# First quad of four fixed experts, sliced gate weights, a first projection by contraction slices, and down weights from GpSimd's queue

### What is the reference?

```python
# layer 0's mixer: GLU of a projection, a depthwise convolution of 31 taps, layer norm, output projection
# layer 1's mixer: attention with a shared latent key and value
h = h + out
h = h + hier_moe(rmsnorm(h, g_ffn[i]), w_group[i], b_group[i], w_inner[i], b_inner[i],
                 w_exp_gate[i], w_exp_up[i], w_exp_down[i])
h = ple_add(h, p[i], g_ple[i], w_ple_gate[i], b_ple_gate[i], w_ple_proj[i])
...
def hier_moe(u, ...):
    g_sel = jnp.argmax(g_logits, axis=-1).astype(jnp.int32)
    vals, idx = lax.top_k(in_sel, TOP_K)
    gate = jax.nn.softmax(vals, axis=-1) * g_w
    expert_id = g_sel[:, None] * EXPERTS_PER_GROUP + idx.astype(jnp.int32)
    return moe_experts(x, expert_id, gate, w1, w3, w2).reshape(shp)
...
    def expert_block(args):
        xblk, e = args
        hmid = jax.nn.silu(xblk @ w1[e]) * (xblk @ w3[e])
        return hmid @ w2[e]
...
def ple_add(h, p_i, g, w_gate, b_gate, w_proj):
    gate = jax.nn.sigmoid(rmsnorm(h, g) @ w_gate + b_gate)
    return h + gate * (p_i @ w_proj)
```

### What was edited?

Four experts are fixed instead of three, and those four are the first quad: their selection is made from the ranks alone, before the other experts' turns are worked out. The arithmetic of overflow turns moves into the experts' block, ahead of VectorE's first turn there, and the first expert's second dispatch moves behind its down product. The down weights of the experts at places 2 to 26 are issued by GpSimd; up weights and the first and last down weights stay with SyncE. The gate's weights come in four loads of 256 columns. In the convolution the input projection's weights come in eight slices of the contraction instead of four of columns; the first three output chunks are summed together, slice by slice, from unnormalised inputs and scaled afterwards; VectorE takes three tap chunks, TensorE five, and VectorE makes all diagonals. Scratch tiles share a room that a later tile uses.

```diff
-FIXED = UPS
+FIXED = 4
 DOUBLES = 4
-BEFORE, BETWEEN = 3, 5
+BEFORE, BETWEEN = 2, 5
...
-def load_conv_in(sp, s, io, q):
-
-    w = s.ring[:, :, :].rearrange("p a n -> p (a n)")[:, 0:DC * 2 * D].rearrange("p (k n) -> p k n", k=DC)
-    src = io["conv_w_in"][0].rearrange("(k p) n -> p k n", p=P)
-    for half in range(2):
-        a = half * D + 256 * q
-        sp.dma_start(w[:, :, a:a + 256], src[:, :, a:a + 256]).then_inc(s.win_in[q].sem, 16)
+def load_conv_in(sp, s, io, k):
+
+    w = s.ring[:, :, :].rearrange("p a n -> p (a n)")[:, 2 * D * k:2 * D * (k + 1)]
+    sp.dma_start(w, io["conv_w_in"][0, k * P:(k + 1) * P, :]).then_inc(s.win_in[k].sem, 16)
...
+        early = 3
+
+        def pair(m):
+            return 2 * m if m < early else 2 * ((m - early) % 2)
+
+        def lin(m):
+            return acc[:, DC - 1 - m, :]
+
+
+        dve_chunks, pe_chunks = [0, 3, 6], [1, 2, 4, 5, 7]
...
+                for k in range(16):
+                    pe.matmul(s.ps[:, 7, 0:P], s.ones[:], s.ones[:], start=True, stop=True)
+                for k in range(DC):
+                    own = (s.raw_act, s.raw_dve)[k % 2]
+                    pe.wait_ge(own.sem, own.at(k // 2 + 1))
+                    pe.wait_ge(s.win_in[k].sem, s.win_in[k].at(16))
+                    if k == 1:
+                        pe.wait_ge(s.taps_in.sem, s.taps_in.at(16))
+                        for n in range(DC + 2, len(first)):
+                            turn(pe, s, g0 + n, first[n][0])
+                    if k == 5:
+                        pe.wait_ge(s.turned_out_dve.sem, (g0 + len(first) + 1) // 2)
+                        pe.wait_ge(s.summed.sem, s.summed.at(DC - 1))
+                        pe.matmul(s.ps[:, 6, 0:T], s.ones[:], s.rstd[:], start=True, stop=True).then_inc(s.sums.sem, 1)
+                    for m in range(early):
+                        for half in range(2):
+                            a = half * D + m * P
+                            done = pe.matmul(s.ps[:, pair(m) + half, 0:T], w_in[:, k, a:a + P], raw[:, k, :],
+                                             start=(k == 0), stop=(k == DC - 1))
+                        if k == DC - 1:
+                            done.then_inc(s.conv_mm.sem, 1)
...
+                for c in range(1, DC):
+                    half = (s.squares_act, s.squares_dve)[c % 2]
+                    dve.wait_ge(half.sem, half.at(c // 2 + 1 - DC // 2))
+                    if c > 1:
+                        dve.wait_ge(s.summed.sem, s.summed.at(c - 1))
+                    V.tensor_tensor(s.rstd[:], s.rstd[:] if c > 1 else squares[:, 0, :], squares[:, c, :], ALU.add)\
+                        .then_inc(s.summed.sem, 1)
+                turned_copy(nc, dve, s, g0 + DC + 2, first[DC + 2][1])
+                dve.wait_ge(s.taps_moved.sem, s.taps_moved.at(1))
+                dve.wait_ge(s.const_in.sem, s.const_in.at(16))
+                for i in range(3):
+                    diagonal(i)
...
+                def scale(m):
+                    V.tensor_tensor(sig[:, m % 2, :], s.ps[:, pair(m) + 1, 0:T], s.rstd[:], ALU.mult)\
+                        .then_inc(s.scaled.sem, 1)
+                    V.tensor_tensor(lin(m), s.ps[:, pair(m), 0:T], s.rstd[:], ALU.mult).then_inc(s.scaled.sem, 1)
+
+                scale(0)
+                scale(1)
+                dve.wait_ge(s.scaled.sem, s.scaled.at(4))
                 gate(0)
-                gates_at = {(0, 14): 1, (1, 6): 2, (1, 28): 3, (2, 16): 4, (3, 2): 5, (3, 20): 6}
+                gate(1)
+                dve.wait_ge(s.conv_z.sem, s.conv_z.at(1))
+                scale(2)
+                dve.wait_ge(s.scaled.sem, s.scaled.at(6))
+                gate(2)
+                gates_at = {(0, 12): 3, (1, 2): 4, (1, 22): 5, (2, 0): 6, (2, 18): 7}
...
-                busy(pe, 12)
+                busy(pe, 2)
...
+                ranks = s.ps[:, 1, 0:3 * E].rearrange("p (t e) -> p t e", e=E)[:, :, 0:FIXED]
+                link(V.scalar_tensor_tensor(out=early[:], in0=col(s, "iota")[:, FIXED:2 * FIXED]
+                                            .rearrange("p (a e) -> p a e", a=1).broadcast_to([P, 3, FIXED]),
+                                            scalar=float(SLOT), in1=ranks, op0=ALU.mult, op1=ALU.add))
+                link(V.scalar_tensor_tensor(out=early[:], in0=ranks, scalar=float(SLOT), in1=early[:],
+                                            op0=ALU.is_lt, op1=ALU.mult))
+                for k in range(2):
+                    last = V.tensor_tensor(early_sum[:, k], A[:, k, :, 0:FIXED], early[:], ALU.mult)
+                link(last)
+                link(V.tensor_reduce(early_rel[:].rearrange("p (k t) -> p k t", k=2), early_sum[:], AX.X, ALU.add))
+                halves = select(nc, s, m.sel[:, :, P:WIDE], early_rel, 0, P)
+                link(next(halves))
+                next(halves).then_inc(s.sel_ready.sem, 1)
...
-                link(V.scalar_tensor_tensor(out=row[:], in0=beyond[:], scalar=float(SLOT * (TURNS + MAX_OVER)),
-                                            in1=slot[:], op0=ALU.mult, op1=ALU.add))
-                link(V.tensor_tensor(m.rel[:, 0:6], row[:].rearrange("p k t -> p (k t)"),
-                                     col(s, "group_at")[:, 0:1].broadcast_to([P, 6]), ALU.subtract))
-                halves = select(nc, s, m.sel[:, :, P:WIDE], m.rel, 0, P)
-                link(next(halves))
-                next(halves).then_inc(s.sel_ready.sem, 1)
...
-        def down_at(n):
-            return s.down_in[n % DOWNS].at(16 * (n // DOWNS + 1))
+        def on_pool(n):
+            return DOWNS <= n < CUT - 1
+
+        def down_ready(engine, n):
+            group = s.down_pool if on_pool(n) else s.down_in
+            loaded = len([q for q in range(n % DOWNS, n + 1, DOWNS) if on_pool(q) == on_pool(n)])
+            engine.wait_ge(group[n % DOWNS].sem, group[n % DOWNS].at(16 * loaded))
 
         def overflow(engine):
+            engine.wait_ge(s.placed.sem, s.placed.at(1))
...
+        def down_on(engine, p):
+            engine.wait_ge(s.down_done.sem, s.down_done.at(LAST[p - DOWNS] + 1))
+            e = expert_at(engine, p) if p >= FIXED else p
+            load_down(engine, s, io, p, e + layer * E, (s.down_pool if on_pool(p) else s.down_in)[p % DOWNS].sem)
+
         with nc.Block() as block:
+            @block.gpsimd
+            def _(pool):
+                for p in range(DOWNS, CUT - 1):
+                    down_on(pool, p)
...
                 def up(p):
                     sp.wait_ge(s.up_done.sem, s.up_done.at(LAST[p - UPS] + 1))
-                    load_up(sp, s, io, p, expert_at(sp, p) + layer * E, s.up_in[p % UPS].sem)
+                    e = expert_at(sp, p) if p >= FIXED else p
+                    load_up(sp, s, io, p, e + layer * E, s.up_in[p % UPS].sem)
 
                 def down(p):
-                    sp.wait_ge(s.down_done.sem, s.down_done.at(LAST[p - DOWNS] + 1))
-                    e = expert_at(sp, p) if p >= FIXED else p
-                    load_down(sp, s, io, p, e + layer * E, s.down_in[p % DOWNS].sem)
+                    down_on(sp, p)
 
                 for p in range(UPS, CUT):
                     up(p)
-                    down(p - 1)
...
-                    if fill_at(e) is not None:
+                    if e and fill_at(e) is not None:
...
                     expert_down(pe, s, down_view(s, p), hidT[:], 3 + e % 2).then_inc(s.down_done.sem, 1)
+                    if e == 0:
+                        dispatch(*fill_at(e))
...
-                choose(1)
+                cmp, nb, over_end, later_at = m.cmp, m.nb, m.over_end, m.later_at
+                tmp, shift, later, owner = m.tmp, m.shift, m.later, m.owner
+                link = chained(dve, s.dve)
+                link(V.tensor_tensor(cmp[:], m.counts[:].rearrange("p (e a) -> p e a", a=1).broadcast_to([P, E, 8]),
...
+                V.tensor_scalar(m.over[0:1, 0:1], over_end[0:1, E - 1:E], 0.0, None, ALU.add)\
+                    .then_inc(s.placed.sem, 1)
+                s.n_link = link.made[0]
...
+                    if e == 0:
+                        choose(1)
...
 def load_ple_gate(sp, s, io, layer):
-    sp.dma_start(ple_weights(s)[0], io["w_ple_gate"][layer].rearrange("(k p) n -> p k n", p=P)).then_inc(s.ple_in.sem, 16)
+    w, src = ple_weights(s)[0], io["w_ple_gate"][layer].rearrange("(k p) n -> p k n", p=P)
+    for q in range(4):
+        cols = slice(2 * P * q, 2 * P * (q + 1))
+        sp.dma_start(w[:, :, cols], src[:, :, cols]).then_inc(s.ple_in[q].sem, 16)
...
                 def gate_products(c):
+                    if c % 2 == 0:
+                        pe.wait_ge(s.ple_in[c // 2].sem, s.ple_in[c // 2].at(16))
```

More of the change, by code:

```diff
@@ L230, in setup_state @@
     s.wout_in = Count(ctx, nc, "wout_in")
-    s.ple_in = Count(ctx, nc, "ple_in")
+    s.ple_in = [Count(ctx, nc, f"ple_in{i}") for i in range(4)]
     s.ple_proj_in = Count(ctx, nc, "ple_proj_in")
@@ L267, in setup_state @@
```

(144 more changed lines are left out.)

153 lines of the change are left out of this document (52 added, 101 removed).

### What does the profiler show before the change?

One profiled execution on the slowest core, in us unless ns is written; L12 is line 12 of the kernel. 1 busy time (PEld: TensorE's weight loads), 2 busy tenths in 40 slices (PEclk: granted clock), 3 DMA queues, 4 the chain that ended last, 5 costly groups with the idle time before them and its releaser, 6 DMA issues. The chain is left out here.

```text
span 1467.6 us, 25425 instructions
## 1 busy us (share of the span) xinstructions
PE 1168.2 (80%) x10797; PEld 762.8 (52%) x10797; DVE 513.4 (35%) x1422; ACT 322.1 (22%) x835; POOL 25.0 (2%) x33
## 2 busy tenths in 40 slices
PE   8999896857849585889988887997876957857777
PEld 7767654534425342467665556664443534424346
DVE  4972612212222121354856551342122212212245
ACT  4573230101101010142233330231110101101133
POOL 0100000000000000001011100000000000000000
PEclk9999998978979787989979995998887978878899
DMA  9644299999999999983034425649999999999970
GB/s 266 209 192 186 115 400 427 426 427 427 426 427 426 427 423 425 422 274 115 1 138 150 166 74 226 251 188 427 427 426 427 427 426 427 426 427 426 425 293 30
DMA packets 61163, 464.11 MB, mean 316 GB/s; under 512 B 17532, under 2 KB 28825, under 8 KB 35422
## 3 DMA queue, kind: packets, MB, share of 16 engines
q1 hardware_dynamic: 58830, 442.95, 73.1%
q0 software_dynamic: 1792, 18.88, 3.5%
q10 hardware_dynamic: 416, 0.53, 0.1%
HBM read 460.80 MB, written 2.49 MB: 316 GB/s over the span
## 5 line engine op out<-in xcount | busy, mean ns | idle before, releaser
L983 PE MATMUL ps<-area,hiddenT 128*32 128x256 f32 x2304 | 191.0, 488 | 204.8 <-issue 201.7
L983 PEld LDWEIGHTS ps<-area,hiddenT 128*32 128x32 f32 x2304 | 89.7, 135 | 287.6 <-issue 261.3
L1691 DVE COPY y<-ps 32x256 f32<-32x256 f32 x140 | 58.3, 417 | 424.2 <-PE ps L983 423.0
L973 PE MATMUL ps<-area,uT 128*32 128x256 f32 x2560 | 161.5, 406 | 19.7 <-issue 8.9
L973 PEld LDWEIGHTS ps<-area,uT 128*32 128x32 f32 x2560 | 92.3, 118 | 85.4 <-issue 31.1
L1631 ACT COPY y<-ps 32x256 f32<-32x256 f32 x140 | 51.0, 364 | 382.4 <-PE ps L983 381.5
L1333 PE MATMUL ps<-sel,u_rows 128*128 128x256 f32 (+3 forms) x480 | 124.5, 386 | 0.2 <-DVE sel L1305 0.2
L973 PE MATMUL ps<-area,xsT 128*32 128x256 f32 x2048 | 124.4, 396 | 0.0
L1749 DVE TENSOR_TENSOR hidden<-silu,ps 128x128 f32<-128x128 f32 x72 | 20.7, 288 | 260.7 <-ACT silu L1647 260.7
L973 PEld LDWEIGHTS ps<-area,xsT 128*32 128x32 f32 x2048 | 75.6, 117 | 47.7 <-issue 12.3
L1333 PEld LDWEIGHTS ps<-sel,u_rows 128*128 128x128 f32 (+1 forms) x480 | 77.1, 187 | 44.3 <-issue 35.1
(11 more groups left out here) (382 smaller groups left out, 1270.6 us busy)
## 6 DMA issues: line engine op xcount, KB each, us to landing
area<-in_w_exp_gate_dram SPq DMA_DIRECT2D x64, 2048.0 KB, 21.9
area<-in_w_exp_up_dram SPq DMA_DIRECT2D x64, 2048.0 KB, 26.2
area<-in_w_exp_down_dram SPq DMA_DIRECT2D x64, 2048.0 KB, 23.3
area<-in_conv_w_in_dram SPq DMA_DIRECT2D x8, 1024.0 KB, 11.9
area<-in_w_ple_gate_dram SPq DMA_DIRECT2D x2, 4096.0 KB, 32.2
area<-in_conv_w_out_dram SPq DMA_DIRECT2D x1, 4096.0 KB, 19.1
area<-in_w_o_dram SPq DMA_DIRECT2D x1, 4096.0 KB, 12.9
area<-in_w_uq_dram SPq DMA_DIRECT2D x3, 768.0 KB, 9.8
```

Source lines behind the costliest of these rows:

```text
L973: last = pe.matmul(s.ps[SLOT * j:SLOT * (j + 1), bank, 0:2 * P].rearrange("p (a f) -> p a f", a=2), xT[:, k, :], up[:, :, k, j * P:(j + 1) ...
L983: last = pe.matmul(s.ps[SLOT * g:SLOT * (g + 1), bank, 0:q], hidden[:, SLOT * j:SLOT * (j + 1)], down[:, j, g * q:(g + 1) * q], start=(j = ...
L1691: last = V.tensor_copy(y[a:a + SLOT, (e // PER) % 2, g * q4:(g + 1) * q4], s.ps[SLOT * g:SLOT * (g + 1), 3 + e % 2, 0:q4])
```

### How long did it take before?

| what | before |
|---|---|
| median of three runs | 1465.16 us |
| the profiled execution, and its span | 1469.39 us, 1467.6 us |
| TensorE, VectorE, ScalarE busy | 80%, 35%, 22% of the span |
| GpSimd busy | 2% |
| read from HBM | 460.80 MB, 316 GB/s over the span |
| tap sums on VectorE, four chunks | 31.7 + 26.5 us |
| convolution, 0 to 95 us: VectorE busy from 45 to 95 | 49.81 of 50 us |
| first projection's products on TensorE | 7.4 + 52.6 us |
| selection by rank, first quad, layer 1 (VectorE) | ends before 959.46 us |
| idle time of TensorE before the gate's products | 12.7 us, for the gate weights |

### What happened to the run time?

New time over old: 0.9892, so faster.

The kernel after takes 1449.13 us (median of four runs, 1447.73 to 1450.43) against 1465.28 us before: a ratio of 0.9892, with a 95% interval of 0.9875 to 0.9909. It is 16.2 us faster.

What follows compares the result with a forecast made beforehand. The weight stream, at 423 to 429 GB/s, sets each expert stage's time. Start 9.4, gate 12 and convolution 4 us: 1465.2 less 25.4 is about 1440 us, 8 in 10 between 1428 and 1455.

Steps and rivals of the forecast that it cites:

- The dispatch: Routing of both layers: dispatch begins near 954.8 instead of 959.46, first load with it; 4.7 us sooner, 9.4 over two layers.
- the forecast's 15 or so: Layer 1's routing: some 15 small VectorE steps stand between reading the ranks at 952.13 and the end of the selection.
- The overflow arithmetic: Moved behind the expert stage's start, it delays the first expert's hidden rows by about 2 us, under a full queue.
- The gate's slices: Gate at the stages' end: products start when a quarter of the weights has landed, about 6 us sooner each, 12 us.
- The convolution: VectorE loses one of four tap chunks (14.5 us), takes 7 us of diagonals and scalings, starts later; counted 4 us gain.
- its own next clause: Convolution: TensorE, busy throughout, gains little.
- The down weights in GpSimd's queue: Expert stages: down loads in GpSimd's queue change nothing while the sum is bound by bandwidth.
- The forecast's rival: GpSimd's queue moves down weights at 367 GB/s against 413: 31 us more, kernel 1472 us; chance of slower 0.09.

### Why was the prediction right in its direction and too large in its sum?

The main cause: the weight stream of each expert stage runs at 426 GB/s from the fourth expert's load almost to its end, before and after, so that its start sets its end, and the selection of the first quad (the four experts whose tokens are gathered first) from the ranks alone starts it sooner. With the routing part of the change alone the kernel took 1453.29 us against 1465.88 before in the same comparison; with everything but the early place of the selection it took 1458.25, 9.1 us more than the 1449.13 of the whole change.

- *The dispatch (the 48 products that gather the first quad's tokens) comes 4.7 us sooner and the first load behind the router with it, 9.4 us over two layers.* Right, and a little small. (Between the ranks and the selection stood 26 small VectorE operations, 952.30 to 957.78 us, and not the forecast's 15 or so; it had read the times rightly.) In layer 1 the dispatch went from 16.19 us behind the stage's begin (943.27 to 959.46) to 11.42 us, 4.8 us sooner. The fourth expert's load gained 5.7 us, from 30.47 to 24.75 us, since it leaves 0.05 us behind the end of the first up products (951.44 + 3.66 = 955.10), where before 0.99 us lay between them (972.75 to 973.74). A fixed fourth expert needs no number read from the router's table: with the selection late again but this expert still fixed, the load left 0.05 us behind those products too (963.95 to 964.00). The forecast had left out that term.
- *The overflow arithmetic delays the first expert's hidden rows by about 2 us, under a full queue.* Right in kind, and half the size. In layer 1 the first expert's down products waited 2.16 us for them (until 957.26 us), and the fourth load had left at 955.15. But 1.15 us of such a wait stand in layer 0 too, where the up products took 5.35 us instead of 3.66 and the arithmetic was done in time. So the delay is about 1.0 us.
- *The gate's slices give 6 us per layer, 12 in all.* This step failed. The forecast took TensorE's 12.7 us of idle time, charged to the gate's load, for the time that an earlier landing gives back. That idle time begins at TensorE's own last product, and inside it the residual sums and the scaled inputs of the gate's products are still being made: 3.70 us of it remain with the slices, when the weights are there. From the last up products to the first gate product only 2.55 and 2.83 us per layer were won. With the gate in one load the kernel took 1451.13 us, 2.0 us more than with slices, less than the traces say and not clear of the spread.
- *The convolution gives 4 us, as VectorE loses a tap chunk.* This step failed too, by the traces, and its own next clause told why: TensorE is busy throughout. It was busy for 98.5 of the first 106 us before and 100.5 of 106.5 after. The chunk that VectorE lost became 64 more products on TensorE, whose tap products took 17.89 us instead of 14.43. VectorE had been done early already: before the change it waited 10.00 us for TensorE at the block's end, and with the new convolution 7.3. With the routing part alone, and so the convolution of before, the load behind the block left at 105.52 us; with the new convolution, in the runs with the selection late or the down weights on SyncE, it left at 105.57.
- *The down weights in GpSimd's queue change nothing.* Right: with them on SyncE again the kernel took 1449.57 us. The forecast's rival, 31 us more because GpSimd's queue had moved only 367 GB/s, did not come. That rate came from the queue's earlier traffic, 16 gathers of cache pages among it; the 2 MB loads run at 424 GB/s in it.

So of 25.4 us the 9.4 of the start became 11.4 by the traces (10 to 13 by the runs), the 12 of the gate 2 to 5, and the 4 of the convolution nothing. That the time stayed inside the range was in part luck: 16 of the 25.4 us came from the two steps that failed, and a start worth more than forecast and a range up to 1455 us made up for them. Both failed terms were credited to an engine's idle or busy time without asking what else ends at the same place.

The Trainium skill, "DMA: Bandwidth & Descriptors", section "Where 436 GB/s comes from", puts the ceiling of the ports into on-chip memory at 435 GB/s, and has the memory side, with a core's half of about 358, bind transfers from HBM. This trace stays below the first, at 426 GB/s sustained from HBM on this one core; it lies above the second, and the measurement decides here.

### What carries over to other kernels?

Where a stream is bound by bandwidth from its first load to its last, look for what its first load waits for, and take out of that path all that the first piece of work does not need: here the slots of the 29 chosen experts stood in front of a quad that could be fixed. An idle time charged to a late transfer is an upper bound: subtract what the other operands of the same instruction, and the end of the block, would have cost anyway. And look at the engine that takes over the work before counting on a gain: here it already ran almost without a gap, and the move bought nothing that the traces show.

### What did the runs show of the hardware that was not expected?

The granted clock differs between executions, and that costs more time than most parts of this change win. In the run with the down weights on SyncE, layer 0's routing took 33.31 us (150.03 to 183.34) where the run with the gate in one load needed 24.72 with the same instructions there. The first run's 48 dispatch products, and those of the kernel after (each from its timeline):

```profile
161.96 14.90 PE L1349 MATMUL ps<-sel,u_rows 128*128 128x128 f32 x48
```

```profile
164.16 8.50 PE L1349 MATMUL ps<-sel,u_rows 128*128 128x128 f32 x48
```

The stretch of the 14.90 us, and two of the run with the gate in one load, whose dispatch products took 8.49 us from 161.48 on (busy us and instructions of TensorE, its weight loads, VectorE, ScalarE and GpSimd, then granted clock, transfer share, GB/s):

```profile
160.00:179.00 19.00, 17.42 (x64) 13.07 (x68) 7.64 (x38) 4.03 (x10) 0.00 (x0) 0.52 0.09 38
```

```profile
160.00:167.00 7.00, 6.48 (x36) 5.01 (x37) 6.41 (x33) 1.62 (x5) 0.00 (x0) 1.00 0.26 107
167.00:174.80 7.80, 6.63 (x82) 4.56 (x81) 3.63 (x17) 2.53 (x5) 0.00 (x0) 1.00 0.00 0
```

A granted clock of 0.52 is nearly all at 1.2 GHz, and 1.00 is 2.4 GHz. Ahead of these products TensorE had run the same short products in both runs with the same two waits of about 1 us. The Trainium skill, "TensorE: Matmul & The Clock Gate", section "What's actually happening", has these two levels and none between; the 14.90 against 8.50 us are in line with that. Attention shows the same: from the page table's load to layer 1's routing the six traces take 268.4, 268.7, 268.7, 269.3, 273.8 and 274.3 us, at mean granted clocks of 0.93, 0.93, 0.92, 0.92, 0.91 and 0.89, the last of them the kernel before. Two single traces can thus differ by 5 to 9 us in code that is the same in both, and the medians carry that spread: the run with the down weights on SyncE had one execution of 1459.44 us among five, the others from 1446.76 to 1450.65.

The mean clock of a whole execution goes with the down weights' queue, and the time does not follow it. It was 0.893 to 0.903 in all 18 executions with these loads in GpSimd's queue, and 0.877 to 0.891 in the 31 with them on SyncE whose clock is on record. Why is not shown; the place of TensorE's waits changes with the queue. Yet the kernel after (1449.13 us) and the same kernel with the loads on SyncE (1449.57 us) take the same time within the spread: in the expert stages TensorE waits for the stream at either clock.
